# Turned meta probabilities in the bank of the values' output, and three Newton steps for the query norm's root

## The diff under test

The transposed meta probabilities are written to bank 7, columns 0 to 127, and no longer to bank 6, columns 128 to 255. `turn_probs` of an even step then waits until VectorE has read the scores of its own step, and not those of the next one, and `turn_probs` of every step but the first also waits until ScalarE has copied out the values' output of the step before. The root of the query norm is made with three Newton steps, not four.

```diff
             def turn_probs(s):
                 pe.wait_ge(sem("p_ready"), s + 1)
                 pe.wait_ge(sem("p_low_ready"), s + 1)
                 if s % 2 == 0:
-                    pe.wait_ge(sem("s_read"), s + 2)
+                    pe.wait_ge(sem("s_read"), s + 1)
                 if s:
                     pe.wait_ge(sem("pt_ready"), s)
+                    pe.wait_ge(sem("o_out"), s)
                 for hh in range(HEADS):
                     tr(acc[:, 2 + hh // 4, 128 * (hh % 4):128 * (hh % 4) + 128], pnw[:, hh, :], ident)
-                tr(acc[:, 6, 128:256], pnm[:, :, :].rearrange("p a b -> p (a b)"),
+                tr(acc[:, 7, 0:128], pnm[:, :, :].rearrange("p a b -> p (a b)"),
                    ident).then_inc(sem("t_ready"), 1)
...
             def turned(s):
...
                 nc.scalar.activation(ptm[:, :].rearrange("p (c q) -> p c q", q=CHUNK)[:, :, ::-1],
-                                     acc[:, 6, 128:256].rearrange("p (c q) -> p c q", q=CHUNK),
+                                     acc[:, 7, 0:128].rearrange("p (c q) -> p c q", q=CHUNK),
                                      ACT.Copy).then_inc(sem("pt_ready"), 1)
...
             def q_root(n):
...
-                for _ in range(4):
+                for _ in range(3):
                     newton(root, var_q, t)
```

## The computation

```python
q = head_rms_norm(q, q_gain) * (HEAD_DIM ** -0.5)      # x * rsqrt(mean(x*x) + EPS) * gain
k = head_rms_norm(k, k_gain)
...
s_r = jnp.einsum('bcqngd,bcjnd->bngcqj', qr, k_blk) + bias_r   # keys: 16 meta, 64 of the chunk before, 64 of this one
p_r = sink_softmax(s_r, sink_b)
o_r = jnp.einsum('bngcqj,bcjnd->bcqngd', p_r, v_blk)
...
return o @ w_o
```

## The kernel as it stood

| | before |
|---|---|
| median of 3 runs | 2009.03 us (2006.67 to 2009.52) |
| the profiled execution: its own time / its span | 2012.72 us / 2010.9 us |
| mean granted TensorE clock | 0.991 |
| TensorE busy | 1980.7 us (98%) |
| VectorE busy | 1171.9 us (58%) |
| ScalarE busy | 888.8 us (44%) |
| GpSimd busy | 68.9 us (3%) |

### Profiler output for the unedited kernel

How to read it: one execution, slowest core, us unless ns; L and a number is a source line. 1 busy time by engine, 2 the same in 40 slices (tenths; PEclk the granted TensorE clock), 3 DMA queues, 4 the chain that set the end, 5 groups by cost and what they waited for, 6 DMA issues and landing times.

```text
span 2010.9 us, 34457 instructions
## 1 busy us (share of the span) xinstructions
PE 1980.7 (98%) x14089; PEld 1832.8 (91%) x14089; DVE 1171.9 (58%) x1228; ACT 888.8 (44%) x1070; POOL 68.9 (3%) x68
## 2 busy tenths in 40 slices
PE   9989999999999999999999999999999999999999
PEld 6878999999999999999998899988888888888887
DVE  6887654545554545454766675664655555565554
ACT  4625443434334343343554554443444444344443
POOL 4120000000000000000000110000000000000000
PEclk9999999999999999999999989999999999999999
DMA  6224586555555555555544234555555555655554
GB/s 162 65 85 151 185 215 179 173 178 172 174 177 172 175 176 172 178 172 174 177 143 140 95 116 167 179 175 170 191 184 194 186 191 180 197 188 175 202 187 156
DMA packets 190523, 338.20 MB, mean 168 GB/s; under 512 B 19544, under 2 KB 32280, under 8 KB 190312
## 3 DMA queue, kind: packets, MB, share of 16 engines
q1 hardware_dynamic: 176472, 332.21, 51.1%
q10 hardware_dynamic: 12896, 3.03, 1.0%
q0 software_dynamic: 1024, 0.98, 0.2%
HBM read 333.68 MB, written 2.14 MB: 167 GB/s over the span
## 4 chain that ended last, share of the span: by engine, by line
PE 91%; DVE 5%; issue 2%; ACT 1%; DMA 1%; POOL 0%; SPq 0%; POOLq 0%; ACTq 0%; DVEq 0%
PE acc L289 49%; PE acc L445 18%; PE acc L404 12%; PE acc L406 6%; PE acc L696 2%; ACT e_sb L1188 1%; DVE wlo L273 1%; DMA raw<-in_s_w_in 1%; PE acc L918 0%; PE acc L807 0%; PE acc L434 0%; ACT whi L268 0%; DVE z L1583 0%; PE acc L784 0%; PE acc L904 0%
## 5 line engine op out<-in xcount | busy, mean ns | idle before, releaser
L273 DVE TENSOR_TENSOR wlo<-raw,whi 128x1024 fp32r<-128x1024 f32 x608 | 739.8, 1225 | 613.0 <-ACT whi L268 612.8
L268 ACT ACTIVATE whi<-raw 128x1024 fp32r<-128x1024 f32 x608 | 640.1, 1059 | 949.0 <-PE acc L289 580.5
L289 PE MATMUL acc<-hg_hi,whi 128*128 128x272 f32 (+1 forms) x1344 | 391.0, 291 | 2.9 <-issue 1.4
L289 PE MATMUL acc<-hg_hi,wlo 128*128 128x272 f32 (+1 forms) x1344 | 388.6, 289 | 0.0
L289 PE MATMUL acc<-hg_lo,whi 128*128 128x272 f32 (+1 forms) x1344 | 386.7, 288 | 0.0
L404 PE MATMUL acc<-hg,whi 128*128 128x512 f32 x1024 | 359.7, 394 | 0.0
L289 PE MATMUL acc<-a_hi,whi 128*128 128x272 f32 x1152 | 332.8, 289 | 1.4 <-DVE a_lo L1656 1.4
L289 PE MATMUL acc<-a_hi,wlo 128*128 128x272 f32 x1152 | 333.7, 290 | 0.0
L289 PE MATMUL acc<-a_lo,whi 128*128 128x272 f32 x1152 | 331.6, 288 | 0.0
L406 PE MATMUL acc<-hg,wlo 128*128 128x256 f32 x1024 | 288.2, 281 | 0.0
L289 PEld LDWEIGHTS acc<-hg_hi,whi 128*128 128x128 f32 x1344 | 255.1, 190 | 5.5 <-issue 3.7
(11 more groups left out here) (317 smaller groups left out, 1837.8 us busy)
## 6 DMA issues: line engine op xcount, KB each, us to landing
raw<-in_mlp_w SPq DMA_DIRECT2D x512, 512.0 KB, 3.7
raw<-in_attn_w_qkv SPq DMA_DIRECT2D x40, 512.0 KB, 3.7
raw<-in_attn_w_o SPq DMA_DIRECT2D x32, 512.0 KB, 3.6
raw<-in_s_w_in SPq DMA_DIRECT2D x16, 512.0 KB, 3.5
raw<-in_s_w_out SPq DMA_DIRECT2D x16, 512.0 KB, 3.9
raw<-in_s_w_glu SPq DMA_DIRECT2D x8, 512.0 KB, 3.7
xs<-in_x SPq DMA_DIRECT2D x8, 256.0 KB, 8.9
bias_w<-bias_by_distance ACTq DMA_DIRECT2D x2, 1024.0 KB, 12.3
```

The source lines that it names most:

```text
L268: nc.scalar.activation(whi[:, k, :, :], raw[:, k, :, :], ACT.Copy).then_inc(sem("hi_split"), 1)
L273: nc.vector.tensor_tensor(wlo[:, k, :, :], raw[:, k, :, :], whi[:, k, :, :], ALU.subtract).then_inc(sem("lo_split"), 1)
L289: m = nc.tensor.matmul(o, w[:, k, t, 128 * n:128 * n + 128], xx[:, kt + t, cols], start=first and t == 0 and j == 0 and not (packed and n ...
```

## Measured

New time over old: 0.9974, so close to no change.

| | before | after |
|---|---|---|
| median of 9 runs each | 2008.71 us (2006.46 to 2010.46) | 2002.92 us (2001.65 to 2005.01) |
| ratio after / before | | 0.9974, 95% interval 0.9966 to 0.9983 |
| span of the profiled execution | 2010.9 us | 2001.2 us |
| mean granted TensorE clock | 0.991 | 0.996 |

A forecast was written before the change was run, and what follows sets the result against it. The prediction took TensorE, busy for 98% of the span, to bound the kernel. Two waits shortened by 0.64 + 0.1 us each gave 2009.0 - 1.5 = 2007.5 us, range 2004.5 to 2010.5 us.

The forecast's parts named there:

- only the waits ahead of the transposes matter: In attention TensorE stands still long only ahead of the transposes of steps 0 and 4, 4.5 us together.
- steps 2 and 6: Attention steps where TensorE did not wait for the probabilities, so the dropped Newton step was claimed to give nothing.
- such hidden waits: Waits of attention steps 2 and 6, hidden where TensorE is slowed, claimed to come back in part; no size given.
- a Newton step is 0.64 us on the path: Three operations and their links in the query norm's root, 1064.87 to 1065.51 us, claimed to reach the transposes' wait entirely.
- the moved bank gives about 0.1 us a step: Ahead of the transposes, dropping the next scores' read uncovers GpSimd's scaling, ending almost as late: about 0.1 us a step.
- the new wait for the values' output costs nothing: In step 1 ScalarE's copy ends at 1089.27 us, before the probabilities at 1090.54 us, so no cost.
- a shorter standstill may also spare stretches at the lower clock: Possible extra gain in TensorE's clock: two stretches spared, 2 us of work each, would give about 2003.5 us.
- The 0.50 stretch that the forecast took its price from: Stretch at 1104 us: 4 us at a granted clock of 0.50, claimed to lose 2 us of work.
- The forecast 1.5 us: Total gain ahead of the transposes of steps 0 and 4: 2 x (0.64 + 0.1) = 1.5 us.

## Review

### Why the prediction was too small

The main cause of the measured gain (medians 2008.71 to 2002.92 us, 5.8 us; ratio 0.9974, 0.9966 to 0.9983) is a shorter chain to the transposes in all four KV groups, 3.3 us. This is read from traces without a stretch at half clock right behind the transposes: from the scaling of the first queries to the last `values` the kernel before, its standstills partly filled with eight idle matmuls each, took 153.11 us, and the changed kernel 149.79 us. Beside it there seem to be fewer stretches in which TensorE runs at half clock right behind its standstill, some 2 us. This second part is less certain: it rests on the timed runs of that same filled kernel, which with the chain as long as ever took 0.9989 (0.998 to 0.9998) of the time before, 2.2 us less. The two sum to 5.5 us. With the standstills filled in both kernels the medians are 2.6 us apart (2006.88 and 2004.31 us), somewhat less than 3.3 us, and in two groups of its trace the filling costs the changed kernel 0.33 to 0.40 us.

- That TensorE is the bound and only the waits ahead of the transposes matter: right in the place, but the waits were counted where the trace showed them, and that is the step that failed first. The forecast said that in attention steps 2 and 6 (groups 1 and 3) TensorE did not wait, so that a shorter chain gives nothing there. It did not wait there because in the profiled execution it had been slowed to half clock in the scores just before (1102 to 1108 and 1180 to 1187 us). With idle matmuls ahead of the transposes, and no such slowing in group 3, TensorE still waited 1.23 us there. The forecast named such hidden waits, but only as a loss that would eat into a gain of clock, and not as places where the shorter chain pays. In the changed kernel it waits in all four groups, and they are shorter than those of the filled kernel before by 0.75, 0.86, 0.86 and 0.86 us. With a further Newton step left out of the changed kernel, all four became shorter again, by 0.47 to 0.64 us each.
- That a Newton step is 0.64 us on the path: right. With four Newton steps in place of three, the moved bank kept, the groups without half clock behind the transposes are longer by 0.60 to 0.69 us.
- That the moved bank gives about 0.1 us a step: too small. Alone it shortened those groups by 0.17 to 0.26 us. In the kernel before the transposes began 0.22 us after GpSimd's last operation, in the changed kernel 0.05 us after it; the forecast counted the 0.07 us by which VectorE's read ends later, not that its release also took longer to reach TensorE.
- That the new wait for the values' output costs nothing: right where it was read, in the first group, where the copy ends 1.27 us before the probabilities are ready.
- That a shorter standstill may also spare stretches at the lower clock, two of them for 2003.5 us: this was named, and left out of the sum. By the timed runs some 2 us of it belonged there. Both stretches in question stood in the trace of before, right behind the two standstills of 2.19 and 2.30 us, at 1078 and 1156 us, and each made its group 1.6 us longer than in the filled kernel. The 0.50 stretch that the forecast took its price from, 2 us, lay elsewhere, in the scores, and cost next to nothing, since TensorE then waits less at the transposes. That 2003.5 us lies near the measured median is in part luck: it takes 4 us from the clock and none from groups 1 and 3, where about 2 us came from the clock and 1.7 us from these groups.
- The forecast 1.5 us was therefore 2 x 0.74 us where 4 x 0.83 us and about 2 us of clock were to be had. The range ended at 2004.5 us, above the median of 2002.92 us.

Whether the two halves of the change simply add, the times do not decide: the moved bank alone took 0.9995 (0.9986 to 1.0004) of the time before, the three Newton steps alone 0.9991 (0.9982 to 1.0), both 0.9974, and the product of the two, 0.9986, lies just outside the interval of the whole (0.9966 to 0.9983) but has an uncertainty as wide of its own. Each alone still left standstills of 2.02 us (bank) and 2.23 us (steps) in its trace, and a stretch at half clock followed both. The Trainium skill, page "TensorE: Matmul & The Clock Gate", section "Part 1: The HAM clock gate", states that the gate knows two rates, half and full, set by how busy TensorE has been of late, and that the point of change differs from run to run. The traces agree on the two rates: in whole stretches of 2 us the granted clock is 0.50 or 1.00. For the fall of the clock they also show a difference between runs: the changed kernel's standstill of 1.96 us was followed by half clock in one execution and twice not in another.

What stays open is how often a stretch falls behind the transposes in an execution without a profile. Each variant has one trace, the changed kernel two, so the share of the clock, some 2 us, rests on the timed runs with the filled standstill and their wide interval, 0.4 to 4.0 us, and not on a count. The mean granted clock of the timed runs points the same way, 0.993 before, 0.994 with the standstills filled, and 0.996 and 0.994 in the two series of the changed kernel, but it also counts stretches in the scores, which cost next to nothing. Chance as the whole cause of the stretches is thus made unlikely and not ruled out.

### What to carry to other kernels

A wait that is missing in a trace may only be hidden, because the engine was slowed just before it: before counting where a shorter chain pays, set aside the groups with a lowered clock and compare the others. A standstill of TensorE of some 2 us can be followed by a stretch at half clock that costs nearly as much again, here 1.6 us, so look at the clock in the stretch after each such wait. Filling the wait with matmuls that nobody needs can tell the two costs apart without touching the chain, if enough groups are otherwise undisturbed; here one of four was, and the timed runs had to carry the rest.

### What the runs showed of the hardware

- Standstills ahead of the transposes of 2.02, 2.19, 2.23 and 2.30 us were each followed by a stretch at half clock; of five between 1.80 and 1.96 us one was; none of 1.33 us or less was. Such a stretch lengthened its group by about 1.6 us (1.60 and 1.61 in the kernel before, 1.55 in the changed kernel).
- In the eight traces, four groups each, 18 groups had half clock in their scores. None of them stood still for more than 1.03 us ahead of its transposes, and none had half clock right behind them as well.
- Half clock also came without any standstill of the kind, in the scores, where TensorE was busy all the time with many small matmuls (in the changed kernel between 1060 and 1066 us; it had been busy 2.00 of 2.00 us in each stretch from 1056 us on, with 28 matmuls at 1058 to 1060 us). It cost the group next to nothing where the chain over VectorE and ScalarE was as long anyway (37.14 us for that group, 37.15 us for the next).
- Eight matmuls with no use ahead of the transposes of each group, 1.11 us from the first's start to the last's end, made the kernel before about 2 us faster (ratio 0.9989, 0.998 to 0.9998), and changed the kernel with the shorter chain by nothing that could be measured.
